# Weight splits between tiles and banks, adds between copies of turned x, and another order at the end of the state-space mixer

**Profile.** One profiled execution on the slowest core, in us unless ns is written; L12 is line 12 of the kernel. 1 busy time (PEld: TensorE's weight loads), 2 busy tenths in 40 slices (PEclk: granted clock), 3 DMA queues, 4 the chain that ended last, 5 costly groups with the idle time before them and its releaser, 6 DMA issues.

```text
span 3126.7 us, 33949 instructions
## 1 busy us (share of the span) xinstructions
PE 2943.8 (94%) x14657; PEld 2442.4 (78%) x14657; DVE 1377.4 (44%) x1915; ACT 999.4 (32%) x1262; POOL 78.0 (2%) x92
## 2 busy tenths in 40 slices
PE   5999998899999989999997999999999998899998
PEld 5878777787777768888884788888888886688886
DVE  4345246744522674333454543325433364544234
ACT  3322332432233223222444432224222254342122
POOL 0010000000000000000100000000000100000000
PEclk9999999899999989999999999999999999999999
DMA  5122212222121213222520223222232351123222
GB/s 193 68 87 76 80 41 81 88 86 81 54 94 41 81 41 116 99 99 99 110 95 28 81 95 119 97 95 101 99 112 95 111 93 54 68 89 112 96 95 81
DMA packets 40661, 275.88 MB, mean 88 GB/s; under 512 B 5492, under 2 KB 5682, under 8 KB 8768
## 3 DMA queue, kind: packets, MB, share of 16 engines
q1 hardware_dynamic: 35136, 253.77, 24.0%
q0 software_dynamic: 4560, 16.27, 2.4%
q10 hardware_dynamic: 816, 3.67, 0.3%
HBM read 269.50 MB, written 2.10 MB: 87 GB/s over the span
## 4 chain that ended last, share of the span: by engine, by line
PE 85%; DVE 9%; ACT 4%; issue 2%; DMA 0%; ACTq 0%; DVEq 0%; POOLq 0%
PE G L366 15%; PE G L367 14%; PE G L368 14%; PE G L378 11%; PE G L380 10%; PE G L379 10%; DVE w_lo L1393 2%; PE A L650 1%; ACT w_hi L960 1%; PE A L889 1%; ACT work L1342 1%; PE A L867 1%; PE A L551 1%; PE A L877 1%; PE A L665 1%
## 5 line engine op out<-in xcount | busy, mean ns | idle before, releaser
L366 PE MATMUL G<-xT_hi,w_hi 128*128 128x512 f32 (+1 forms) x2368 | 881.4, 372 | 32.4 <-issue 8.2
L1393 DVE TENSOR_TENSOR w_lo<-raw,w_hi 128x2048 fp32r<-128x2048 f32 x236 | 536.6, 2274 | 828.1 <-ACT w_hi L960 827.3
L368 PE MATMUL G<-xT_hi,w_lo 128*128 128x512 f32 (+1 forms) x2368 | 871.4, 368 | 0.0
L367 PE MATMUL G<-xT_lo,w_hi 128*128 128x512 f32 (+1 forms) x2368 | 871.1, 368 | 0.0
L960 ACT ACTIVATE w_hi<-raw 128x2048 fp32r<-128x2048 f32 x236 | 447.4, 1896 | 961.9 <-PE G L380 516.4
L366 PEld LDWEIGHTS G<-xT_hi,w_hi 128*128 128x128 f32 x2368 | 449.8, 190 | 120.7 <-issue 28.4
L368 PEld LDWEIGHTS G<-xT_hi,w_lo 128*128 128x128 f32 x2368 | 449.5, 190 | 73.8
L367 PEld LDWEIGHTS G<-xT_lo,w_hi 128*128 128x128 f32 x2368 | 449.8, 190 | 69.8
L378 PE MATMUL G<-w_hi,h_hi 128*128 128x512 f32 x704 | 274.7, 390 | 0.0
L380 PE MATMUL G<-w_hi,h_lo 128*128 128x512 f32 x704 | 274.0, 389 | 0.0
L379 PE MATMUL G<-w_lo,h_hi 128*128 128x512 f32 x704 | 273.9, 389 | 0.0
(11 more groups left out here) (277 smaller groups left out, 2956.1 us busy)
## 6 DMA issues: line engine op xcount, KB each, us to landing
raw<-in_stream SPq DMA_DIRECT2D x240, 1024.0 KB, 4.8
lnr<-in_ln_rows POOLq DMA_DIRECT2D x6, 1024.0 KB, 5.4
row<-in_rows POOLq DMA_DIRECT2D x6, 512.0 KB, 7.4
x<-in_x ACTq DMA_DIRECT2D x1, 2048.0 KB, 10.6
out<-x SPq DMA_DIRECT2D x4, 512.0 KB, 2.6
shift_t<-work POOLq DMA_DIRECT2D x32, 62.0 KB, 16.1
cst<-in_const ACTq DMA_DIRECT2D x1, 1474.0 KB, 13.7
cst<-in_const POOLq DMA_DIRECT2D x1, 1472.0 KB, 7.3
```

The costliest lines, as they stand in the source:

```text
L366: mm(o, a, hi[:, c, at:at + n], start=start and own_start, stop=False, **k)
L367: mm(o, a, lo[:, c, at:at + n], start=False, stop=False, **k)
L368: return mm(o, wl[:, col:col + P], hi[:, c, at:at + n], start=False, stop=stop, **k)
L1393: tt(w_lo[:, s, 0:nk, :], raw[:, r, 0:nk, :], w_hi[:, s, 0:nk, :].bitcast(F32), ALU.subtract).then_inc(lo_done, 1)
```

**Timings so far.**

- time, median of 3: 3129.5 us (3128.88 to 3130.36)
- the profiled execution's own time: 3128.51 us
- its span in the trace: 3126.7 us
- TensorE (PE) busy: 2943.8 us, 94%
- weight loads (PEld) busy: 2442.4 us, 78%
- VectorE (DVE) busy: 1377.4 us, 44%
- ScalarE (ACT) busy: 999.4 us, 32%
- chain that ended last, by engine: PE 85%, DVE 9%, ACT 4%, issue 2%
- mean granted TensorE clock: 0.984

**Computes.**

```python
def hybrid_layer(x, mem, pre_g, post_g, w_in, conv_w, conv_b, dt_bias, a_log, d_skip,
                 ssd_norm_g, mem_norm_g, w_mem_kv, w_out):
    hn = rmsnorm(x, pre_g)
    proj = hn @ w_in
    ...   # split into ret_q/k/v/g, xbc, z, dt_raw, sb_q/k/v/g, mem_q/g
    y_ret = retention(ret_q, ret_k, ret_v) * jax.nn.silu(ret_g)
    y_ssd = ssd_mixer(xbc, z, dt_raw, conv_w, conv_b, dt_bias, a_log, d_skip, ssd_norm_g)
    y_sb = stick_breaking(sb_q, sb_k, sb_v) * jax.nn.silu(sb_g)
    y_mem = memory_read(mem_q, rmsnorm(mem, mem_norm_g), w_mem_kv) * jax.nn.silu(mem_g)
    y = jnp.concatenate([y_ret, y_ssd, y_sb, y_mem], axis=-1) @ w_out
    return x + rmsnorm(y, post_g)

def retention(q, k, v):          # 4 heads of 128, chunks of 128 positions
    ...                          # rope; scores with decay inside a chunk, a running state between chunks
    mu = jnp.mean(y, axis=-1, keepdims=True)
    var = jnp.mean(jnp.square(y - mu), axis=-1, keepdims=True)
    y = (y - mu) * lax.rsqrt(var + NORM_EPS)
    return y.reshape(b, s, h * dv).astype(dt)

def ssd_mixer(xbc, z, dt_raw, conv_w, conv_b, dt_bias, a_log, d_skip, norm_g):
    xbc = lax.conv_general_dilated(xbc, conv_w[:, None, :], ...)   # causal, 4 taps, 1024 channels
    xbc = jax.nn.silu(xbc + conv_b)
    xs, bm, cm = jnp.split(xbc, [GROUP_WIDTH, GROUP_WIDTH + SSD_BC], axis=-1)
    delta = jax.nn.softplus(dt_raw.astype(jnp.float32) + dt_bias.astype(jnp.float32))
    ...                          # chunks of 128: y_diag inside a chunk, y_off from the state of those before
    y = (y_diag + y_off).reshape(b, s, SSD_HEADS, P) + x_heads * d_skip.astype(dtype)[:, None]
    y = y.reshape(b, s, GROUP_WIDTH) * jax.nn.silu(z)
    y = rmsnorm(y.reshape(b, s, SSD_GROUPS, SSD_NORM_GROUP), norm_g.reshape(SSD_GROUPS, SSD_NORM_GROUP))
    return y.reshape(b, s, GROUP_WIDTH)

def first_block(x, mem, ...):    # two hybrid layers; the second block (two layers of feed-forward,
    for l in range(DEPTH):       # pool, convolution and neighbourhood attention) follows on its output
        x = hybrid_layer(x, mem, ...)
    return x
```

**Change tried.** Four places, in both layers of the first block:

- Retention's last part (`mixed`, with `split_at`): the weight split of VectorE stands behind the second of four gated tiles instead of behind the fourth.
- Convolution (`conv_in` on VectorE, `silu_conv` on ScalarE): the second weight split of each set stands between banks 1 and 2 instead of behind bank 3, on both engines. The adds of the first output half follow the first set directly, ahead of the work on the step sizes.
- Copies of turned x: before, the four adds of the second output half and a weight split preceded the four pairs of copies. Now two adds precede them, two stand before the second pair of copies, and the split before the third.
- End of the state-space mixer: tile 0 is gated and squared while ScalarE takes the exponential of chunk 3, with the squares' unused output in `tA`. In the last layer the norm of tiles 0 to 2 (`rsqrt` of 6 values) and the scaling of tiles 0 and 1 come ahead of the last sum of chunk 3, and `last_out` has the rest.

```diff
--- before.py
+++ after.py
@@ -1103,14 +1103,17 @@
                 tr_hi(mixT_hi, TILES, 1)
 
             def silu_conv(buf):
-                def go():
-                    for b in range(4):
-                        act.wait_ge(g_free[b], Pos.ubase + Pos.u + 2)
-                        fn(buf[:, b, :], buf[:, b, :], ACT.Silu).then_inc(S["conv_silu"], 1)
-                return go
+
+                split()
+                for b in range(4):
+                    if b == 2:
+                        split()
+                    act.wait_ge(g_free[b], Pos.ubase + Pos.u + 2)
+                    fn(buf[:, b, :], buf[:, b, :], ACT.Silu).then_inc(S["conv_silu"], 1)
+                next_unit(1)
 
             def ssd():
-                unit(silu_conv(fA), (4, 4), 1)
+                silu_conv(fA)
                 act.preload_act_table_set(LN_EXP)
                 param(act, Pos.l, "row_in", 2, 2)
                 fn(small[:, 11, 0:8], row[:, A_LOG:A_LOG + 8], ACT.Exp).then_inc(S["dt_al"], 1)
@@ -1119,7 +1122,7 @@
                 fn(small[:, 1, :], small[:, 1, :], ACT.Ln, bias=1.0).then_inc(S["dt_ln"], 1)
                 split()
                 next_unit(2)
-                unit(silu_conv(fB), (4, 4), 1)
+                silu_conv(fB)
                 act.preload_act_table_set(LN_EXP)
                 act.wait_ge(S["dt_sub"], so_far(l, "dt_sub") + 1)
                 fn(small[:, 6, :], small[:, 4, :], ACT.Exp).then_inc(S["dt_ex"], 1)
@@ -1195,7 +1198,8 @@
                     split()
                     tr_hi(mixT_hi, 2, 1, 2)
                 else:
-                    rsqrt(8, preload=False)
+                    rsqrt(6, preload=False)
+                    rsqrt(2, 6, preload=False)
                     tr_hi(mixT_hi, TILES, 1)
                 next_unit(1)
 
@@ -1435,10 +1439,10 @@
                            dst_hi[:, 4 * g:4 * g + 4, t * P:t * P + P].bitcast(F32), ALU.subtract).then_inc(S["tr_lo"], 1)
                         N.tr += 1
 
-            def rsqrt(n, scale, eps):
-
-                ts(rs_v[:, 0:n], rs_v[:, 0:n], scale, eps, ALU.mult, ALU.add).then_inc(S["rs_in"], 1)
-                newton(n)
+            def rsqrt(n, scale, eps, at=0):
+
+                ts(rs_v[:, at:at + n], rs_v[:, at:at + n], scale, eps, ALU.mult, ALU.add).then_inc(S["rs_in"], 1)
+                newton(n, at)
 
             def newton(n, at=0):
 
@@ -1503,19 +1507,20 @@
                    mixT_hi[:, :, t * P:t * P + P].bitcast(F32), ALU.subtract).then_inc(S["tr_lo"], 1)
                 N.tr += 1
 
-            def mixed(prepare=None):
+            def mixed(prepare=None, split_at=TILES - 1):
 
                 for t in range(TILES):
                     if prepare:
                         prepare(t)
                     gated(t)
-                split()
+                    if t == split_at:
+                        split()
                 for t in range(TILES):
                     low(t)
 
-            def add_out(half, first=False):
-
-                for b in range(4):
+            def add_out(half, first=False, banks=range(4)):
+
+                for b in banks:
                     done(b)
                     o = y_acc[:, b, half * 512:half * 512 + 512]
                     if first:
@@ -1570,11 +1575,11 @@
                     low(2)
                     low(3)
                 else:
-                    for t in range(TILES):
-                        finish(t)
-                        if t:
-                            low(t - 1)
-                    low(TILES - 1)
+                    finish(2)
+                    low(0)
+                    finish(3)
+                    for t in (1, 2, 3):
+                        low(t)
                 add_out(0)
                 next_unit(1)
                 split()
@@ -1683,7 +1688,7 @@
                     link(tt(m, m, heads(mean_var[:, 4 * t:4 * t + 4, 0]), ALU.subtract))
                     link(tt(m, m, heads(rs_r[:, 4 * t:4 * t + 4]), ALU.mult))
                 next_unit(2)
-                mixed(prepare)
+                mixed(prepare, 1)
 
             SB_AT = (0, 512, 1024, 896)
 
@@ -1712,19 +1717,22 @@
                 mixed()
 
             def conv_in(buf, base):
-                def go():
-                    param(dve, Pos.l, "conv_in")
-                    for b in range(4):
-                        done(b)
-                        f, w = buf[:, b, :], conv[:, base + b, :]
-                        link(ts(f, G[:, b, :], w[:, 3:4], w[:, 4:5], ALU.mult, ALU.add))
-                        for s in (1, 2, 3):
-                            ins = stt(out=f[:, s:], in0=G[:, b, 0:512 - s], scalar=w[:, 3 - s:4 - s], in1=f[:, s:],
-                                      op0=ALU.mult, op1=ALU.add)
-                            if s < 3:
-                                link(ins)
-                        ins.then_inc(g_free[b], 1)
-                return go
+
+                split()
+                param(dve, Pos.l, "conv_in")
+                for b in range(4):
+                    if b == 2:
+                        split()
+                    done(b)
+                    f, w = buf[:, b, :], conv[:, base + b, :]
+                    link(ts(f, G[:, b, :], w[:, 3:4], w[:, 4:5], ALU.mult, ALU.add))
+                    for s in (1, 2, 3):
+                        ins = stt(out=f[:, s:], in0=G[:, b, 0:512 - s], scalar=w[:, 3 - s:4 - s], in1=f[:, s:],
+                                  op0=ALU.mult, op1=ALU.add)
+                        if s < 3:
+                            link(ins)
+                    ins.then_inc(g_free[b], 1)
+                next_unit(1)
 
             def per_head(ap, c=None):
                 return ap.unsqueeze(2).to_broadcast([P, ap.shape[1], 64])
@@ -1732,7 +1740,8 @@
             def ssd():
                 dve.wait_ge(S["dt_p"], so_far(l, "dt_p") + 1)
                 nc.vector.tensor_copy(xn[0:8, 1, 512:1024], A[0:8, 3, :]).then_inc(S["dt_row"], 1)
-                unit(conv_in(fA, 0), (4, 4), 1)
+                conv_in(fA, 0)
+                add_out(0)
 
                 dve.wait_ge(S["dt_t"], so_far(l, "dt_t") + 1)
                 u, ab = small[:, 0, :], small[:, 1, :]
@@ -1746,18 +1755,20 @@
                 stt(out=small[:, 3, :].rearrange("p (t h) -> p t h", h=8), in0=dl.rearrange("p (t h) -> p t h", h=8),
                     scalar=-1.0, in1=small[:, 11, 0:8].unsqueeze(1).to_broadcast([P, 4, 8]),
                     op0=ALU.mult, op1=ALU.mult).then_inc(S["dt_da"], 1)
-                add_out(0)
                 split()
                 next_unit(2)
-                unit(conv_in(fB, 4), (4, 4), 1)
+                conv_in(fB, 4)
                 dve.wait_ge(S["dt_cs"], so_far(l, "dt_cs") + 1)
                 nc.vector.tensor_copy(small[:, 4, :], A[:, 2, 0:32])
                 link(ts(small[:, 5, :], A[:, 2, 32:64], -1.0, None, ALU.mult))
                 tt(small[:, 9, :], small[:, 5, :], small[:, 4, :], ALU.subtract).then_inc(S["dt_sub"], 1)
-                add_out(1)
-                split()
-                next_unit(2)
+                add_out(1, banks=(0, 1))
                 for c in range(TILES):
+                    if c == 1:
+                        add_out(1, banks=(2, 3))
+                    if c == 2:
+                        split()
+                        next_unit(2)
                     dve.wait_ge(S["x_t"], so_far(l, "x_t") + c + 1)
                     nc.vector.tensor_copy(tA[:, c, :], A[:, c % 2, :]).then_inc(S["x_tc"], 1)
                     nc.vector.tensor_copy(xn[:, c // 2, (c % 2) * 256:(c % 2) * 256 + 256],
@@ -1778,9 +1789,16 @@
                     link(tt(m, m, tB[:, c, :], ALU.mult))
                     for g in range(2):
                         v = m[:, g * 256:g * 256 + 256]
-                        link(nc.vector.tensor_tensor_reduce(out=sB[:, 512 + g * 256:768 + g * 256], in0=v, in1=v, scale=1.0,
+                        link(nc.vector.tensor_tensor_reduce(out=tA[:, c, g * 256:g * 256 + 256], in0=v, in1=v, scale=1.0,
                                                             scalar=0.0, op0=ALU.mult, op1=ALU.add,
                                                             accum_out=rs_v[:, 2 * c + g:2 * c + g + 1]))
+                def finish(c):
+                    for g in range(2):
+                        o = mix[:, c, g * 256:g * 256 + 256]
+                        ins = stt(out=o, in0=o, scalar=rs_r[:, 2 * c + g:2 * c + g + 1],
+                                  in1=row[:, SSD_G + g * 256:SSD_G + g * 256 + 256], op0=ALU.mult, op1=ALU.mult)
+                    ins.then_inc(S["tr_src"], 1)
+
                 dve.wait_ge(S["dt_ex"], so_far(l, "dt_ex") + 3)
                 weighted(0)
                 for c in range(TILES):
@@ -1793,6 +1811,9 @@
                     link(tt(t, A[:, 0:2, :].rearrange("p b (h n) -> p (b h) n", n=P),
                             heads(small[:, 4, 8 * c:8 * c + 8], 8), ALU.subtract))
```

(29 more changed lines are left out.)

**Predicted.** The prediction took TensorE (94% busy) to bound the kernel, waiting for VectorE where the change acts. Its terms, 9.5 + 2.6 + 11.2 - 1 = 22.3 us, gave about 3107.5 us; it predicted 3108 us, range 3102 to 3118.

**Effect.** About level: a run takes 0.42% less time than it did.

| | before | after |
|---|---|---|
| time, median of 7 | 3129.73 us (3128.88 to 3130.66) | 3116.27 us (3114.18 to 3120.7) |
| ratio | 1 | 0.9958, 95% interval 0.9946 to 0.9969 |
| span of the profiled execution | 3126.7 us | 3112.3 us |
| its own time | 3128.51 us | 3114.18 us |
| mean granted TensorE clock | 0.984 | 0.987 |

A forecast was written before the change was run, and what follows sets the result against it.

The forecast's parts named there:

- Retention's end: End of retention, both layers: the earlier split removes 3.2 us per layer and 3.1 us of half clock in layer 0; 9.5 us.
- Copies of turned x: Behind the second convolution set: 3.2 us of a 4.2 us wait and 2.4 us of slow clock go; 11.2 us in two layers.
- Convolution: First adds ready about 1.3 us earlier, 2.6 us gained in two layers; second set later, ending just when TensorE needs it.
- The prediction's own way to end slower: Convolution's second set late in both layers, each dropping the clock, and the end loses too: about 3137 us; slower 0.02.
- The mixer's end: Layer 1: turning starts about 3.5 us earlier, first output product as before; no gain, perhaps 1 us lost.
- The later rise of the clock: At the end of the mixer: the clock rises later, perhaps 1 us lost.
- The two small effects: Mixer's end: exponential's 1.1 us gap overfilled by about 0.5 us; layer 0's earlier low part of the memory operand returns that.

**Why the prediction was right in sign and range, and 9 us too large.**

The change made the kernel 13.5 us faster (ratio 0.9958, interval 0.9946 to 0.9969), from 3129.7 to 3116.3 us. The main cause is that two weight splits of VectorE, and with the second of them some adds, no longer stand ahead of work that TensorE waits for: moving the split at retention's end alone gained 10.2 us, and moving the adds and the split at the copies of turned x alone gained 14.2 us, 11.6 us of it at the copies by the trace. The main reason why it was not more is that a third group of splits, inside the convolution, was moved ahead of reads that free the result banks; with these back in their old place the kernel was 12.4 us faster. The prediction was 3108 us with a range of 3102 to 3118, from a sum of 22.3 us; taken from 3129.5 us that sum gives 3107.2 us, where it wrote about 3107.5. Below, a gain or loss of a stretch is read by matching every matmul in one trace with the same matmul in another and comparing their start times.

- **Retention's end, predicted 9.5 us.** The two 3.2 us waits for the split would go, and with them a half-clock stretch worth 3.1 us in layer 0. Right: with this move alone the kernel took 3120.09 us instead of 3130.24 us, and matched matmuls place 9.7 us there. The whole 12 us window around and behind the split in layer 0 is at a granted clock of 1.00, where 7 us behind it had been at 0.55. The Trainium skill, on the page "TensorE: Matmul & The Clock Gate", part 1 on the HAM clock gate, says that the gate has two rates, full and half. The trace agrees: in the kernel after, matmuls of 512 columns start 0.23 us apart at 1134 us, at full clock, and 0.43 us apart at 1021 us, at half.

- **Copies of turned x, predicted 11.2 us in two layers.** Of TensorE's 4.2 us wait for VectorE's copies about 1 us would stay, as two adds instead of four adds and a split stand ahead of them, and the half-clock stretch behind it would go. Right: the wait is 0.7 us, the window behind it is at 1.00, and 11.6 us were gained:

```profile
505.00:518.00 13.00, 11.50 (x67) 9.82 (x68) 10.93 (x15) 0.63 (x1) 4.16 (x4) 1.00 0.25 82
```

- **Convolution, predicted 2.6 us gained. This is the step that failed.** The prediction counted the later end of the second set only against the moment when TensorE turns x, and found that it "ends just when TensorE needs it". It left out who needs the banks earlier. The convolution reads the four banks of `G`, and the output product between the sets writes the same four banks, one after the other. Moving the split between banks 1 and 2 delays the reads of banks 2 and 3 by 4.8 us: 2.5 us in which VectorE waits for ScalarE's half, and 2.3 us for its own. The output product had less slack than that and waited 2.8 us in the first set and 1.6 us in the second, in each layer, 8.8 us in all. The earlier adds, which the prediction did count with 2.6 us, gave part of it back: with the splits left in place they gain 4.2 us, as a half-clock stretch behind the wait for them in layer 1 goes too. With the second splits of both sets back behind bank 3 and all else as changed, the kernel took 3103.89 us, 12.4 us less than with them moved, and no output product waited for the convolution. With only those splits moved on the kernel before, it took 3148.55 us, 18.3 us more. The prediction's own way to end slower, a second set that comes late and drops the clock in both layers, came half true: the output product waits 1.6 us for that set, but windows around it (498 to 505 and 1055 to 1070 us) are at a clock of 1.00. Matched matmuls put the stretch of both sets at -5.7 us with the splits moved and +4.2 us with them left, 9.9 us apart; part of the 9.9 us is the clock, which fell to half behind the 2.8 us wait in layer 1:

```profile
1021.50:1023.50 2.00, 2.00 (x6) 1.59 (x5) 1.96 (x4) 0.77 (x2) 0.00 (x0) 0.50 0.00 0
```

  The wait itself is made by the kernel's semaphores: `G` lies in PSUM, the memory that TensorE's results go to, and `g_free` guards each of its banks. The Trainium skill, page "PSUM — Partial Sum Buffer", section "PSUM bank collisions raise a hardware error", gives as a rule to guard it with semaphores by bank and quadrant, or more simply by bank; no run here tried an unguarded bank.

- **The mixer's end, predicted -1 us.** In layer 1 turning would start about 3.5 us earlier, but the first output product would start as before, because it needs the low part of tile 0, which stands behind the squares of tile 3 and the second norm. This reading was right: matched matmuls have the turning 3.7 us earlier than the work ahead of it and the product 0.2 us earlier. TensorE waited 7.85 us and then 0.56 us before, and waits 3.7 and then 4.1 us now:

```profile
1123.69 1.94 PE L551 MATMUL A<-ident,mix 128*128 128x128 f32 x8 [3.69 <-DVE mix L1798]
...
1128.20 0.88 DVE L1798 SCALAR_TENSOR_TENSOR mix<-mix,rs_r,row 128x256 f32<-128x256 f32 x2
1129.00 0.68 DVE L1506 TENSOR_TENSOR mixT_lo<-A,mixT_hi 128x512 fp32r<-128x512 f32 x1
...
1129.74 0.79 PE L378 MATMUL G<-w_hi,mixT_hi 128*128 128x512 f32 x1 [4.10 <-DVE mixT_lo L1506]
```

  The later rise of the clock that was feared did not come. The trace has +1.1 us in layer 1 and +2.2 us in layer 0, 4.2 us better than the term, with the clock at half for 34.1 us in the two ends instead of 41.0 us. The two small effects named beside it are there: the work put into the exponential's gap overfills it (TensorE's wait behind it went from 0.3 to 0.8 us in each layer), and the wait for the low part of the memory operand in layer 0 went from 2.4 to 1.4 us. With the end put back, four of ten executions took 3114.7 to 3116.2 us, as with the new end, and six took about 10 us more at a lower mean clock, so the times do not settle what this part is worth.

- **What no term held.** 4.4 us of the profiled execution were lost outside the stretches that the change touches, 1.1 us ahead of them and 3.3 us behind, most of it in the second block, where the granted clock was at half for 17.1 us instead of 10.2 us (the last 50 us left out). What moved these stretches was not tested. The executions also spread over 6.5 us, from 3114.18 to 3120.7 us, where those before spread over 1.8 us.

So two of the four terms were right in mechanism and size, 20.7 us predicted and 21.3 us found; the convolution's term had the wrong sign (8.3 us worse than forecast), and two smaller ones, 4.2 us better at the mixer's end and 4.4 us worse outside, about cancel. That they cancel is luck: with the convolution's step wrong, the measured 3116.3 us lies only 1.7 us inside the slow end of the forecast's range.

**What to carry to other kernels.**

When a piece of work is put into the middle of a loop over result banks, list every consumer of every later bank, the next writer of the bank above all, and not only the consumer of the loop's last result; the slack to count is that of the tightest one. A split ahead of which an engine has to wait for its partner's half costs that wait too (2.5 us here, more than the 2.3 us of the work itself). And try each of several moves alone: here two that gained 10 and 14 us alone stood beside one that cost 12 us inside the whole change and 18 us alone, and the sum still looked like a success.

**What was not expected of the hardware.**

A change in the first block moved the granted clock of a stretch more than 500 us later whose code was the same: neighbourhood attention took 16.5 us at a clock of 1.00 in the kernel before and 26 us at 0.50 with only the convolution's splits moved. These 9.5 us are most of the 13.2 us that this kernel's profiled execution lost behind the first block, out of 21.4 us in all. With the mixer's end put back, executions of one and the same kernel fell in two groups about 10 us apart, with mean clocks of 0.986 to 0.987 and 0.982 to 0.984. The kernel before had one such execution among nine in one comparison: 3140.53 us at 0.981, where the other eight took at most 3131.35 us at 0.984 to 0.985. The Trainium skill, page "TensorE: Matmul & The Clock Gate", part 1, says that the number of slow matmuls at a start varies from run to run with the gate's phase. The traces agree that such places vary: half-clock stretches of 3.4 to 27.3 us lie at other matmuls from kernel to kernel, also ahead of any changed code, where matched matmuls already differed by up to 2.7 us. That the gate's phase decides it, no run here shows. A difference of one profiled execution below about 3 us is therefore, by itself, not evidence of a cause.
